# The modulation of a two-layer diffusion trunk: four column groups of the array, and layer 1's set between units of layer 0's expert table

### What does this kernel compute?

```python
def adaln(cvec, w_ada, b_ada):
    m = jax.nn.silu(cvec) @ w_ada + b_ada
    return [t[:, None, :] for t in jnp.split(m, 6, axis=-1)]
...
shift1, scale1, gate1, shift2, scale2, gate2 = adaln(cvec, w_ada, b_ada)
h = rmsnorm(x, g_attn) * (1 + scale1) + shift1
...
x = x + gate1 * ((gf * branch_f + ga * branch_a + gp * branch_p) @ w_out)
h2 = rmsnorm(x, g_ffn) * (1 + scale2) + shift2
x = x + gate2 * peer_ffn(h2, peer_wq, peer_keys, peer_u, peer_v)
```

### What does the change do?

The stationary tile of the conditioning gets 32 columns, two of them filled. Four tiles of weights are multiplied by four column groups of the array, into four quarters (32 partitions) of one bank; a piece is four tiles, two halves. ACT copies all 128 partitions of the bank. What was a transpose becomes a matmul with `fold` (ones at columns 0 and 1 of each quarter) that adds up the four quarters. The 2 MB of constant tables share one tile, `tables`, that also serves as slots 4 to 7 for layer 0's modulation and as the buffer for layer 1's. They are loaded behind layer 0's modulation, and again behind layer 1's.

Layer 1's modulation is taken out from between the scores and the first table. Its twelve pieces run in accumulator banks 4 and 5, one after each group of four units, from the first group to the twelfth. Each piece has one load of 2 MB on SP's queue.

```diff
+ADA = 8
+COLS = 32
...
+        MODN = part(10336, D)
         MODR = part(0, 2 * D, r=("p (s n) -> p s n", dict(s=2)))
...
+        tables = sb("tables", [P, 4, UW])
...
-        cond = sb("cond", [P, 2, KC])
+        cond = sb("cond", [P, KC, COLS])
+        fold = sb("fold", [P, 2])
...
@@ SP
+            def modulation():
+                v = a["w_ada"][0].rearrange("(k p) n -> p k n", p=P)
                 for i in range(6 * KC):
+                    p, k, s = i // KC, i % KC, i % ADA
+                    if i >= ADA:
+                        sp.wait_ge(ada_used, i + 1 - ADA)
+                    slot = raw[:, s, :] if s < SLOTS else tables[:, s - SLOTS, :]
+                    sp.dma_start(slot, v[:, k, p * D:(p + 1) * D]).then_inc(ada_landed[s], 16)
...
-                if not last:
-                    modulation(l + 1, l)
                 for p in range(2):
-                    if not last:
-                        sp.wait_ge(ada_used, l * (6 * KC) + 12 * KC - 2 + 2 * p)
-                    else:
-                        sp.wait_ge(lo_ready, l * LOS + U_PEER + 2 + 2 * p)
+                    sp.wait_ge(lo_ready, l * LOS + U_PEER + 2 + 2 * p)
                     u_load(p, p)
                 u_pair(2, 0)
+                def next_ada(p, g):
+                    sp.wait_ge(next_used, l * 12 + p * 2 + g + 1)
+                    sp.dma_start(tables[:], a["w_ada"][bass.ds(l + 1, 1)].rearrange("o (k p) n -> p (o k) n", p=P)
+                                 [:, 4 * g:4 * g + 4, bass.ds(p * D, D)]).then_inc(next_landed, 16)
+                if not last:
+                    with sp.Fori(0, 6) as p:
+                        for g in range(2):
+                            u_pair(p * 4 + 2 * g + 3, 1)
+                            next_ada(p, g)
+                            act_pair(p * 4 + 2 * g, 0)
+                            u_pair(p * 4 + 2 * g + 4, 0)
+                            act_pair(p * 4 + 2 * g + 1, 1)
+                with sp.Fori(1 if last else 13, AHEAD // 4 + 1) as i:
...
+                if not last:
+                    sp.wait_ge(next_used, l * 12 + 13)
+                    for t, src in TABLES:
+                        sp.dma_start(t, a[src]).then_inc(const_landed, 16)
...
-            sp.wait_ge(ada_used, 6 * KC)
+            sp.wait_ge(ada_used, 6 * KC - SLOTS)
...
@@ ACT
-                if not last:
-                    for p in range(6):
-                        modulation(l + 1, l * ACCS + C_NEXT, p)
...
+                def next_rows(p):
+                    act.wait_ge(next_done, l * 6 + p + 1)
+                    if p:
+                        act.wait_ge(next_turned, l * 6 + p)
+                    for h in range(2):
+                        act.activation(MODN[:, h * HB:(h + 1) * HB], acc[SLOTS + h][:], ACT.Copy).then_inc(next_row, 1)
                 ahead(0, True)
+                if not last:
+                    for p in range(6):
+                        ahead(1 + 2 * p, False)
+                        next_rows(p)
+                        ahead(2 + 2 * p, False)
...
+            act.wait_ge(ada_used, 6 * KC)
+            for t, src in TABLES:
+                act.dma_start(t, a[src]).then_inc(const_landed, 16)
...
@@ PE
+            def turned(b, p, row, used):
+                for j in range(KC):
+                    at = (p % 3) * 2 * KC + 2 * j
+                    mm = pe.matmul(b[:, at:at + 2], row[:, j * P:(j + 1) * P], fold[:], start=True, stop=True)
+                mm.then_inc(used, 1)
...
                 for p in range(6):
+                    for g in range(2):
                         for h in range(2):
...
+                            for j in range(4):
+                                i = p * KC + 4 * g + j
+                                s = i % ADA
+                                if h == 0:
+                                    pe.wait_ge(ada_landed[s], 16 * (i // ADA + 1))
+                                slot = raw[:, s] if s < SLOTS else tables[:, s - SLOTS]
+                                mm = pe.matmul(acc[m % 6][COLS * j:COLS * (j + 1), :], cond[:, 4 * g + j, :],
+                                               slot[:, h * HB:(h + 1) * HB], start=(g == 0), stop=(g == 1))
+                                if h == 1:
+                                    mm.then_inc(ada_used, 1)
+                    pe.drain().then_inc(acc_done, 2)
...
-                if not last:
-                    modulation(l + 1, l * FREES + C_NEXT - C_IN, l * FREED, X_NEXT)
...
+                def next_ada(p, g):
+                    pe.wait_ge(next_landed, l * 192 + 16 * (2 * p + g + 1))
+                    if g == 0 and p:
+                        pe.wait_ge(next_row, l * 12 + 2 * p)
+                    for h in range(2):
+                        for j in range(4):
+                            mm = pe.matmul(acc[SLOTS + h][COLS * j:COLS * (j + 1), :], cond[:, 4 * g + j, :],
+                                           tables[:, j, h * HB:(h + 1) * HB], start=(g == 0), stop=(g == 1))
+                    if g:
+                        pe.drain().then_inc(next_done, 1)
+                    pe.drain().then_inc(next_used, 1)
+                if not last:
+                    for p in range(6):
+                        for g in range(2):
+                            next_ada(p, g)
+                            for j in range(SLOTS):
+                                project(1 + 2 * p + g, j, False)
+                        pe.wait_ge(next_row, l * 12 + 2 * p + 2)
+                        turned(bank(X_NEXT + p // 3) if p % 3 == 0 else aux[(X_NEXT + p // 3) % 2], p, MODN, next_turned)
...
@@ DVE
+                for t in range(TB):
+                    gates(t)
                 if not last:
                     modulation(l + 1, l * AUXS, X_NEXT)
...
-                for t in range(TB):
-                    gates(t)
```

More of the change, by code:

```diff
@@ L80 @@
 C_Q = C_OUT + 6
-C_NEXT = C_Q + 12
-C_V = C_NEXT + 12
+C_V = C_Q + 12
 ACCS = C_V + 6 - C_IN
-FREES = ACCS - 12
+FREES = ACCS
 assert ACCS % 6 == 0
@@ L263, in build @@
         layer_free = sem("layer_free")
-        ada_landed = [sem(f"ada_landed{i}") for i in range(SLOTS)]
+        ada_landed = [sem(f"ada_landed{i}") for i in range(ADA)]
+        next_landed = sem("next_landed")
+        next_used = sem("next_used")
+        next_done = sem("next_done")
+        next_row = sem("next_row")
+        next_turned = sem("next_turned")
         ada_used = sem("ada_used")
@@ L584, in squares, with modulation @@
                     act.drain().then_inc(ms_ready, 1)
-            def modulation(n, use, p):
-                if not (isinstance(n, int) and p < 2):
-                    act.wait_ge(modr_used, n * 6 + p - 1)
+            def modulation(p):
+                if p >= 2:
+                    act.wait_ge(modr_used, p - 1)
                 for h in range(2):
-                    act.wait_ge(acc_done, use + 2 * p + h + 1)
-                    act.activation(MODR[0:2, p % 2, h * HB:(h + 1) * HB], acc[(2 * p + h) % 6][0:2, :], ACT.Copy).then_inc(modr_ready, 1)
+                    act.wait_ge(acc_done, C_ADA + 2 * p + h + 1)
+                    act.activation(MODR[:, p % 2, h * HB:(h + 1) * HB], acc[(2 * p + h) % 6][:], ACT.Copy).then_inc(modr_ready, 1)
             def layer(l, last):
@@ L743, in _ @@
             for p in range(6):
-                modulation(0, C_ADA, p)
+                modulation(p)
                 if p == 0:
@@ L775, in _ @@
             pe.sem_inc(unit_used, SLOTS)
[L776 to L782, removed]
-                    if p % 3 == 0:
[L784 to L790, removed]
+            pe.sem_inc(next_used, 1)
@@ new lines, in _, with modulation, turn @@
+            pe.wait_ge(first_landed, 48)
+            def turned(b, p, row, used):
[3 more added lines that the diff above has]
+                mm.then_inc(used, 1)
+                if p % 3 == 2:
+                    pe.drain().then_inc(aux_done, 1)
+            def modulation():
+                def turn(p):
+                    pe.wait_ge(modr_ready, 2 * p + 2)
+                    if p % 3 == 0:
+                        pe.wait_ge(aux_free, X_MOD + p // 3 + 1)
+                    turned(aux[(X_MOD + p // 3) % 2], p, MODR[:, p % 2], modr_used)
@@ L792, in modulation @@
                 for p in range(6):
[L793 to L795 removed]
+                    for g in range(2):
                         for h in range(2):
                             m = 2 * p + h
[L798 to L807 removed]
+                            if g == 0 and m < 6:
+                                pe.wait_ge(acc_free, m + 1)
+                            elif g == 0:
+                                pe.wait_ge(modr_ready, m - 5)
+                            for j in range(4):
[8 more added lines that the diff above has]
+                                    mm.then_inc(ada_used, 1)
@@ L808, in modulation @@
+                    pe.drain().then_inc(acc_done, 2)
                     if p:
-                        turned(p - 1)
```

(21 more changed lines are left out.)

45 lines of the change are left out of this document (16 added, 29 removed).

### What does the profiler show before the change?

How to read it: one execution, slowest core, us unless ns; L and a number is a source line. 1 busy time by engine, 2 the same in 40 slices (tenths; PEclk the granted TensorE clock), 3 DMA queues, 4 the chain that set the end, 5 groups by cost and what they waited for, 6 DMA issues and landing times.

```text
span 3433.2 us, 47500 instructions
## 1 busy us (share of the span) xinstructions
PE 3277.9 (95%) x16498; PEld 2778.2 (81%) x16498; DVE 2046.7 (60%) x4132; ACT 1014.2 (30%) x1348; POOL 1004.0 (29%) x434
## 2 busy tenths in 40 slices
PE   8898989999999999999997989899999999999997
PEld 1576665499999998888886767689999999888886
DVE  0345458900399937777754464599059964777775
ACT  0222222233344332222222222233343433222221
POOL 0442341255534340000005424446553443000000
PEclk9999999999999999999998999999999999999998
DMA  8723334645466675665644323234456667565562
GB/s 287 243 92 105 104 110 148 236 168 177 172 210 208 210 271 214 226 232 214 227 161 144 111 80 107 102 122 173 169 187 204 214 207 265 221 239 217 225 233 88
DMA packets 252712, 628.70 MB, mean 183 GB/s; under 512 B 26768, under 2 KB 130768, under 8 KB 231760
## 3 DMA queue, kind: packets, MB, share of 16 engines
q1 hardware_dynamic: 240944, 619.79, 51.4%
q10 hardware_dynamic: 11680, 7.78, 0.8%
HBM read 524.20 MB, written 107.06 MB: 184 GB/s over the span
## 4 chain that ended last, share of the span: by engine, by line
issue 77%; POOL 22%; POOLq 1%; DMA 0%; DVE 0%; DVEq 0%
POOL wlo L538 21%; POOLq L537 0%; POOL rstd L534 0%; POOLq L533 0%; POOLq L550 0%; DMA u<-in_g_final 0%; DVE x L1464 0%; POOLq L542 0%; DVEq L1465 0%; DVE z L1097 0%; POOLq L141 0%; POOLq L546 0%; DVEq L1086 0%; POOLq L554 0%; DVE nhalf L1082 0%
## 5 line engine op out<-in xcount | busy, mean ns | idle before, releaser
L538 POOL TENSOR_TENSOR wlo<-raw,whi 128x1024 fp32r<-128x1024 f32 x400 | 987.8, 2472 | 1247.2 <-ACT whi L601 645.9
L1010 PE MATMUL acc<-lt_hi,whi 128*128 128x384 f32 x2048 | 696.3, 340 | 8.6 <-POOL wlo L538 8.6
L1010 PE MATMUL acc<-lt_lo,whi 128*128 128x384 f32 x2048 | 687.4, 336 | 0.0
L1010 PE MATMUL acc<-lt_hi,wlo 128*128 128x384 f32 x2048 | 687.0, 335 | 0.0
L1036 PE MATMUL acc<-whi,bt_lo 128*128 128x512 f32 x1536 | 597.9, 389 | 0.0
L1036 PE MATMUL acc<-whi,bt_hi 128*128 128x512 f32 x1536 | 597.9, 389 | 0.0
L1036 PE MATMUL acc<-wlo,bt_hi 128*128 128x512 f32 x1536 | 597.9, 389 | 0.0
L695 ACT ACTIVATE whi<-raw 128x1024 fp32r<-128x1024 f32 x256 | 271.6, 1061 | 748.0 <-PE acc L1036 748.0
L1430 DVE TENSOR_TENSOR wlo<-raw,whi 128x1024 fp32r<-128x1024 f32 x256 | 316.0, 1235 | 243.7 <-ACT whi L695 243.7
L1407 DVE TENSOR_SCALAR u<-iota,u 128x128 f32<-128x128 f32 x768 | 398.3, 580 | 42.9 <-issue 31.7
L1010 PEld LDWEIGHTS acc<-lt_hi,whi 128*128 128x128 f32 x2048 | 386.4, 189 | 8.9 <-issue 8.9
(11 more groups left out here) (149 smaller groups left out, 3421.4 us busy)
## 6 DMA issues: line engine op xcount, KB each, us to landing
raw<-in_ut SPq DMA_DIRECT2D x128, 1024.0 KB, 5.0
raw<-in_peer_v SPq DMA_DIRECT2D x128, 1024.0 KB, 4.8
raw<-in_w_ada SPq DMA_DIRECT2D x96, 512.0 KB, 4.9
acts<-u SPq DMA_DIRECT2D x128, 384.0 KB, 2.3
gmat<-u SPq DMA_DIRECT2D x48, 1024.0 KB, 5.1
z<-gmat SPq DMA_DIRECT2D x32, 1536.0 KB, 7.9
u<-acts SPq DMA_DIRECT2D x32, 1536.0 KB, 8.2
raw<-in_w_gate SPq DMA_DIRECT2D x24, 1024.0 KB, 5.1
```

Of the source, the lines that this page charges most:

```text
L538: pool.tensor_tensor(wlo[:, slot], raw[:, slot], whi[:, slot].bitcast(F32), ALU.subtract).then_inc(lo_ready, 1)
L1010: mm = pe.matmul(acc[j][:, 0:T], w[:, j, c * P:(c + 1) * P], x[:, c, :], start=(c == 0 and q == 0), stop=(c == KC - 1 and q == 2))
```

### How long did it take before?

| what | us |
|---|---|
| median of 3 executions | 3430.69 (3430.19 to 3432.68) |
| the profiled execution, its own time | 3435.16 |
| its span, first to last instruction | 3433.2 |

### What was expected?

PE was taken as the bound, busy 95% of the span. Layer 1's -87.1 + 28.8 + 7.8 = -50.5 and layer 0's -17.5 sum to -68, from the median 3363 us; range 3348 to 3390.

### What happened to the run time?

The kernel now needs 1.6% less time.

| | before | after |
|---|---|---|
| median of 4 executions each, us | 3430.8 | 3377.18 (3374.45 to 3379.63) |
| ratio after to before | | 0.984 (0.983 to 0.986) |
| profiled execution, its own time | 3435.16 | 3375.0 |
| its span | 3433.2 | 3372.9 |

The change makes the kernel 53.6 us faster by the medians. The median lies 14 above the forecast of 3363, inside the stated range (3348 to 3390) and on the side that was forecast.

What follows compares the result with a forecast made beforehand.

Steps and rivals of the forecast that it cites:

- What goes, layer 1: Between layer 0's scores and first table: of 95.4 us, 87.1 go with layer 1's modulation and 8.3 stay.
- the 3.8 us of the small loads: Seven loads for layer 1 ahead of ACT's weight copies, no longer covered by modulation, delay the table's first unit 3.8 us.
- What comes: Among the first table's groups: twelve pieces at 2.4 us, 28.8 us, plus 7.8 us for turning the rows.
- The turns: Row transposes become fp32 matmuls with two records each: six at 1.3 us, 7.8 us in layer 1 (ends 4 and 10).
- The 2 MB loads: One per piece, on SP: landing in 10.8 us, about 13 us into a 16.6 us group, hidden with 4 us cover.
- Layer 0: Modulation before the first pass: faster with four column groups, unit 4 at 125 in place of 142.07, 17.5 us earlier.
- the transfers bound it: Layer 0's modulation: PE needs 2.4 us per four tiles, so transfers limit; last tile at 89, column values at 94.
- the tables' 5.7: Constant tables (2.1 MB) moved behind layer 0's modulation add 5.7 us to the transfers ahead of unit 4's weights.
- Pairs: Rival: four groups stream only as two pairs, 4.1 us a piece; layer 1 gains 29.6, total 3384; chance 0.08.
- In turn: Rival: column groups run one after another, 7.6 us a piece; layer 1 +12, layer 0 gains 10, total 3433; chance 0.04.
- exposed loads: Rival: weight loads cannot slip under another group's matmul; 9.0 us a piece, layer 1 +29, total 3460; chance 0.03.
- Late load: Rival: the 2 MB come 5 us after PE wants them, 11 times, 55 us; total 3418; chance 0.05.

Runs made afterwards that it cites:

- late_columns: Changed kernel with layer 1's seven small column-value loads issued by ACT behind the first table's four weight copies, not ahead: 3370.1 us, 0.982 of before.
- toep_pool: Changed kernel with all sixteen Toeplitz copies of the bias issued by GpSimd (POOL) in place of ACT: 3370.1 us, 0.983 of before.
- two_groups: Changed kernel with layer 1's pieces on two column groups in place of four, same sixteen records: 3398.2 us, 0.9905 of before.

### Why was the prediction right, and where it was off?

**What goes, layer 1.** Predicted 87.1, with 8.3 left: measured 87.1, and the wait is 8.28. Reading the rest off layer 1 was right to a tenth, and `late_columns` shows that the 3.8 us of the small loads were rightly placed.

**What comes.** A piece: 2.4 predicted, 2.40 measured. The two-group rows of the pooling step carried over to four. The turns were mis-sized: 6 x 1.3 = 7.8 was taken from the rows of the old transposes, but a turn takes 1.84 us for sixteen records and adds 1.56 beside a piece (four times), 1.88 with the drain and 2.32 for the last one alone: 10.4. The first piece's load came 1.35 too late (the small loads ahead of the table had a part in it, as `late_columns` shows), and the clock fall behind the last turn cost 1.67; neither stood in the sum. 28.8 + 10.4 + 1.35 + 1.67 = 42.2 of the 42.5 measured, against 36.6 predicted.

**What was costed at nothing.** The 2 MB loads are hidden but for the first: 9.5 us to landing (10.8 estimated), 245 GB/s in the stretch (263 estimated), and no later piece waits. By the prediction's own signs a wait of PE on such a load was to make it wrong; it happened, at one piece of twelve. The straight-line groups cost nothing: table records keep their 0.173 us. DVE's part stayed covered, and the second reload of the tables too: from the start of group 14 to the end the two traces take the same time.

**Layer 0.** 17.5 predicted, 12.9 measured (9.5 to 13.1 over the kernels with this layer 0), within the ends 9 to 27 but by another mechanism, so that it lies inside them is luck. The step that failed is "the transfers bound it", from which the column values were to come at 94: they came at 99. The transfers were better than assumed (396 GB/s from 50 to 80, where 367 was used), but PE stood 14.35 us for a row behind ACT's DMA issues. The wait costs more than its length: behind it the granted clock is 0.71 on the mean, and the turn takes 3.57 us where it takes 1.92 in `toep_pool`. The prediction counted five issues of ACT for the tables and missed sixteen ahead of them in the same queue, which the trace of before shows with the row 5.7 us late behind them. With the queue cleared and the copies in fewer packets, unit 4 comes at 119.5 (22.6 gained), so the term's working, with the last tile at 89 and the tables' 5.7 in full, was on the cautious side there: the last tiles come at 84.8.

**The sum.** Of the 14 us that the median lies above the forecast, 4.6 are layer 0, 5.9 the table's groups, and the stretch between gives 2.6 back. That makes 7.9; the remaining 6.5 are the two profiled executions' distance from their medians, 4.4 above in one and 2.2 below in the other. The prediction subtracted a gain read from one execution from a median, which is right only to that scatter.

**The rivals.** Pairs (3384) lay nearer to the median than the forecast did, but `two_groups`, which is that rival for layer 1, takes 3398 and 4.08 a piece. The time alone would not have told them apart. In turn (3433) and exposed loads (3460) fell with the 1.92 us. Late load (3418) happened once in twelve times, 1.35 us.

### What carries over to other kernels?

When an engine gets faster, look for what stands ahead of its inputs in every queue, also where the trace of today shows no wait: an issue queue that was late but covered becomes the bound. A matmul with few output columns can be run as several column groups with the price read from one row, and a move is worth what its new place can hide: here neither the groups nor the place alone brought what both did. Check a median by mechanism before it is taken as confirmation; a rival's time lay nearer to it than the right theory's.

### What did the runs show of the hardware?

Issuing the same sixteen DMAs took ACT 17.6 us before and 30.1 after (1.9 each); GpSimd issued them in 11.3 in the same stretch, in some 770 packets where ACT's made some 7400. What stood behind them on ACT waited. What sets the price of an issue was not isolated: the transfers' share was 1.05 in both the earlier trace rows, with four tiles queued before and eight after.

DVE's splits ahead of layer 0's unit 0 take 1.30 us to 2.69 us each while POOL's subtraction runs (100.16 to 109.99 in after), against medians of 0.35 and 0.56 for the same two lines over the run. Unit 0 waits 5.38 us for them. That the subtraction is the cause was not tried.
